# Diagonal conv weights loaded ready made, softmax operations in another order, mixed values ahead of the conv mean

## The chip, the cores and the metric

The kernel runs on all 8 cores of one Trainium2 chip (two dies of four cores). Each core computes its own rows; no core waits for another. The metric is the device time of the slowest core in microseconds.

## What is computed

One step of a hybrid encoder layer, in fp32: 2048 prompt rows and 32 sample rows of width 1024. One input projection feeds a causal depthwise convolution (31 taps over 512 channels, on a gated product) and sliding-window attention in chunks of 64 (8 query heads, 2 key heads, softmax with a sink). Both halves go through one output projection, a LayerNorm, a convolutional FFN and a gated embedding.

```python
c_in = u[..., :CONV_WIDTH] * jax.nn.sigmoid(u[..., CONV_WIDTH:])
c = _causal_dwconv(c_ext, conv_dw_w, conv_dw_b)        # 31 taps per channel
c = jax.nn.silu(_layer_norm(c, conv_ln_g, conv_ln_b))
...
m = jnp.maximum(jnp.max(scores, axis=-1, keepdims=True), s)
p = jnp.exp(scores - m)
return p / (jnp.sum(p, axis=-1, keepdims=True) + jnp.exp(s - m))
...
mix = jnp.concatenate([attn, c], axis=-1) @ w_out
h = _layer_norm(DEEPNORM_ALPHA * x + mix, ln1_g, ln1_b)
```

## The kernel before

Each core takes 256 prompt rows (with the rows before them that the convolutions and the window need) and 4 sample rows, channels on the partitions. All engines run programs written out by hand, one in order per engine, joined by semaphores; there is no scheduler.

**Weights.** They come in panels of 128x1024 fp32 (512 KB), in one order, through one DMA queue that SP issues. A panel lands in one of three `w_raw` buffers; ScalarE casts it to `w_hi` (L820), GpSimd subtracts `w_lo = w_raw - w_hi` (`low_part`, L461), and TensorE multiplies three times for each block: hi x hi, hi x lo, lo x hi (L508 to L510). SP issues panel n when the w_lo of panel n-3 is done. Panels 0 to 7 are gates and values of the convolution, 8 to 13 are k, v and the four q blocks, 14 and on the output projection, then the FFN. Small transfers are issued behind certain panels (`behind`, from L391): before, `ident` and `diag_w` behind panel 3, and `p_raw` behind panel 11.

**Convolution.** Of the four blocks of 128 channels, blocks 0 and 2 run on VectorE, tap by tap (L1091), block 1 half on ScalarE and GpSimd (18 taps) and half on VectorE (`rest_taps`, 13 taps), and block 3 on TensorE and VectorE: `PE_TAPS` taps as fp32 matmuls with diagonal 128x128 tiles `diag` (L536, `conv_taps`), the others as `late_taps` on VectorE. ScalarE makes the 16 tiles from `ident` and a column of `diag_w` (L930) after the cast of panel 3. The late taps wait for `g_pe`, a copy by ScalarE that stands after its cast of panel 13 (L950). `sample_conv` (L1220 to L1233) does the sample rows with small operations whose inputs are both in SBUF. `take_pe_conv` (L1140) joins block 3. `conv_mean` (L616) needs all four blocks and the sample rows.

**Attention.** Three units: units 0 and 1 hold 128 rows and 8 heads each, unit 2 the halo and sample rows (64 rows, 2 heads). For each, TensorE computes scores (L572 to L581), VectorE the maxima (`maxima`, L1172 to L1181), ScalarE the exponentials with their sums (`exps`, L871, L874), VectorE divides half by half (`divide`: `sden` L1187, `sinv` L1189, `prob` L1191), TensorE transposes (`turn`, L590), ScalarE copies (`take_turned`, L879), TensorE multiplies by the values (`mixed`, L602 to L607), ScalarE casts (`take_mixed`, L884) and VectorE forms the low part (`att_low`, L1197). The taps of `TAPS_BEFORE` fill TensorE between these. GpSimd's w_lo of panel 16 waits until the fourth `divide` (unit 1, second half) is done (`prob_done`), and ScalarE's casts of panels 18 and 19 stand after `take_mixed(2)`. The output projection starts when all three `att_low` are done.

```python
if n == REST_BEHIND + 1:
    pool.wait_ge(prob_done, HALVES.index((1, 1)) + 1)
low_part(n, panel_parts(n)[0])
```

After the conv mean VectorE centres, computes two small products of the FFN's state (`state_taps`, L1208 to L1212), scales, and the conv half of the projection follows.

Of the kernel before, what the change touches and what calls it, by code (L numbers as in the profile page):

```python
# [12 lines left out]
P = 128  # L13
# [106 lines left out]
UNITS = 3  # L120
# [3 lines left out]
TAPS_BEFORE = (4, 6, 2, 2, 2)  # L124
# [10 lines left out]
LATE = (10, 2, 2)  # L135
# [63 lines left out]
def build(nc, I, O):  # L199
# [25 lines left out]
    diag = place("diag", [PE_TAPS, P], offset=diag_base)  # L225
    assert PE_TAPS * P <= KB * QW
# [52 lines left out]
    diag_w = place("diag_w", [CONV_K])  # L279
# [13 lines left out]
    def prm(name, k=0, n=1):  # L293
# [81 lines left out]
    with nc.Block() as block:  # L375

        @block.sync
        def _(sp):
# [11 lines left out]
            def behind(n):  # L390
                if n == RS - 1:  # L391
                    sp.dma_start(par[:], I["par"]).then_inc(const_in, 16)
                if n == RS:
                    sp.dma_start(ident[:], I["ident"]).then_inc(ident_in, 16)
                    sp.dma_start(diag_w[:], I["diag_w"]).then_inc(ident_in, 16)
# [6 lines left out]
                if n == 9:  # L402
# [100 lines left out]
        def _(pe):  # L503
# [25 lines left out]
            def conv_taps(count):  # L529

                for k in range(conv_at[0], conv_at[0] + count):
                    if k == 0:
                        pe.wait_ge(diag_done, 1)
                        pe.wait_ge(g_pe_done, 1)
                        pe.wait_ge(conv_done, 2)
                    mm = pe.matmul(ps[:, CONV_BANK, 0:CW], diag[:, k, :], g_pe[:, k:k + CW], start=k == 0, stop=k == PE_TAPS - 1)  # L536
# [11 lines left out]
            def values_by_token(r):  # L548
# [243 lines left out]
        def _(act):  # L792
# [819 lines left out]
```

## Time and profile before

| | |
|---|---|
| time, median of two runs | 366.49 us (365.8 and 367.18) |
| profiled execution | 366.18 us; span of its slowest core 364.1 us |
| spans of the 8 cores | 358.6 to 364.1 us (core 4 the slowest) |
| busy, slowest core: TensorE, VectorE, ScalarE, GpSimd | 91%, 59%, 57%, 70% |
| mean granted TensorE clock, core 4 | 0.969 |
| chain that ended last, by engine | TensorE 67%, VectorE 13%, DMA 6%, ScalarE 5%, GpSimd 5% |

Engines are written PE (TensorE), DVE (VectorE), ACT (ScalarE), POOL (GpSimd) and SP. Times in rows are microseconds from the span's start; a row gives start, duration, engine, line, operation, output and inputs, and in brackets the idle time of the engine before it and what ended it. An fp32 matmul has two records. The granted clock is a share of 2.4 GHz; 0.50 is its lower level, 1.2 GHz.

### The profile page before, as it was taken

What the parts mean: (1) busy time and instruction counts of PE and PEld (TensorE: products, weight loads), DVE (VectorE), ACT (ScalarE), POOL (GpSimd) and SP (SyncE); (2) the same over time, 40 slices, a digit from 0 to 9 for tenths busy, and PEclk for the clock granted to TensorE, in tenths of its full rate; (3) what the DMA queues carried; (4) which work ended last, traced back from release to release, by engine and by line L of the source; (5) the groups of instructions that cost most, each with busy time, mean ns of one, the idle gap of its engine ahead of it and who ended that gap; (6) DMA issues with size and microseconds to landing.
All of it is one profiled execution on the core that took longest, in us unless ns stands there. A gap on an engine that the chain in (4) does not pass through costs nothing.

```text
span 364.1 us, 6572 instructions; the slowest of 8 cores (358.6 to 364.1 us)
## 1 busy us (share of the span) xinstructions
PE 329.6 (91%) x2546; PEld 320.0 (88%) x2546; DVE 215.5 (59%) x491; ACT 206.0 (57%) x372; POOL 256.2 (70%) x135
## 2 busy tenths in 40 slices
PE   0989997948899949999999999999999999999990
PEld 0989997734799949999999999999999999999980
DVE  1389969995776780677787777557566500001056
ACT  3584855462683892666776676657674533434133
POOL 2659999405528843688999998879879788788203
PEclk9999999995999988999999999999999999999996
DMA  7968645101325627266565665646655666555003
GB/s 166 280 177 228 215 119 172 61 0 52 109 74 172 175 63 213 66 189 209 183 204 197 202 207 183 203 144 221 183 170 165 186 191 185 173 166 172 2 0 118
DMA packets 20286, 56.38 MB, mean 155 GB/s; under 512 B 4128, under 2 KB 6688, under 8 KB 20256
## 3 DMA queue, kind: packets, MB, share of 16 engines
q1 hardware_dynamic: 20256, 55.97, 50.9%
q8 instruction: 20, 0.33, 0.4%
q14 instruction: 10, 0.08, 0.1%
HBM read 54.35 MB, written 1.72 MB: 154 GB/s over the span
## 4 chain that ended last, share of the span: by engine, by line
PE 67%; DVE 13%; DMA 6%; ACT 5%; POOL 5%; issue 1%; SPq 0%; DVEq 0%; ACTq 0%
PE ps L508 21%; PE ps L509 21%; PE ps L510 21%; DMA w_raw<-in_panels 6%; POOL w_lo L461 5%; DVE acc L1091 2%; ACT w_hi L820 2%; DVE ps L1238 1%; ACT diag L930 1%; PE ps L616 1%; DVE smx L1177 1%; DVE prob L1191 1%; DVE res L1477 1%; DVE turned L1151 1%; DVE u_part L1209 1%
## 5 line engine op out<-in xcount | busy, mean ns | idle before, releaser
L461 POOL TENSOR_TENSOR w_lo<-w_raw,w_hi 128x1024 fp32r<-128x1024 f32 (+2 forms) x102 | 235.8, 2322 | 84.8 <-ACT w_hi L820 65.4
L820 ACT CAST w_hi<-w_raw 128x1024 fp32r<-128x1024 f32 (+2 forms) x102 | 103.4, 1017 | 77.0 <-DMA w_raw<-in_panels 46.6
L508 PE MATMUL ps<-h_hi,w_hi 128*128 128x264 f32 (+1 forms) x416 | 119.2, 287 | 4.7 <-ACT ple L1000 2.7
L510 PE MATMUL ps<-h_hi,w_lo 128*128 128x264 f32 (+1 forms) x416 | 118.8, 286 | 0.0
L509 PE MATMUL ps<-h_lo,w_hi 128*128 128x264 f32 (+1 forms) x416 | 118.8, 286 | 0.0
L508 PEld LDWEIGHTS ps<-h_hi,w_hi 128*128 128x128 f32 x416 | 79.4, 191 | 5.1 <-issue 2.9
L509 PEld LDWEIGHTS ps<-h_lo,w_hi 128*128 128x128 f32 x416 | 79.5, 191 | 0.0
L510 PEld LDWEIGHTS ps<-h_hi,w_lo 128*128 128x128 f32 x416 | 79.0, 190 | 0.0
L508 PE MATMUL ps<-f_hi,w_hi 128*128 128x262 f32 x176 | 50.4, 287 | 0.0
L510 PE MATMUL ps<-f_hi,w_lo 128*128 128x262 f32 x176 | 50.0, 284 | 0.0
L509 PE MATMUL ps<-f_lo,w_hi 128*128 128x262 f32 x176 | 49.9, 284 | 0.0
L508 PE MATMUL ps<-x_hi,w_hi 128*128 128x320 f32 (+2 forms) x112 | 36.0, 322 | 11.8 <-DVE x_lo L1202 8.3
L509 PE MATMUL ps<-x_lo,w_hi 128*128 128x320 f32 (+2 forms) x112 | 35.6, 318 | 0.0
L510 PE MATMUL ps<-x_hi,w_lo 128*128 128x320 f32 (+2 forms) x112 | 35.5, 317 | 0.0
L1302 DVE SCALAR_TENSOR_TENSOR u_out<-ps,par,u_out 128x262 f32<-128x262 f32 x44 | 21.6, 491 | 22.6 <-ACT u_out L894 21.2
L894 ACT ACTIVATE u_out<-ps,par 128x262 f32<-128x262 f32 x44 | 25.0, 568 | 16.4 <-PE ps L510 16.2
L509 PEld LDWEIGHTS ps<-f_lo,w_hi 128*128 128x128 f32 x176 | 33.3, 189 | 0.1
L508 PEld LDWEIGHTS ps<-f_hi,w_hi 128*128 128x128 f32 x176 | 33.2, 189 | 0.1
L510 PEld LDWEIGHTS ps<-f_hi,w_lo 128*128 128x128 f32 x176 | 33.2, 188 | 0.0
L508 PEld LDWEIGHTS ps<-x_hi,w_hi 128*128 128x128 f32 x112 | 22.0, 197 | 12.5 <-issue 8.3
L1442 DVE TENSOR_TENSOR res<-res,ps 128x262 f32<-128x262 f32 x8 | 3.4, 428 | 48.8 <-PE ps L510 48.8
L1091 DVE SCALAR_TENSOR_TENSOR acc<-ps,par,acc 128x258 f32<-128x258 f32 x78 | 31.6, 475 | 0.0
(188 smaller groups left out, 499.2 us busy)
## 6 DMA issues: line engine op xcount, KB each, us to landing
w_raw<-in_panels SPq DMA_DIRECT2D x90, 512.0 KB, 4.3
w_raw<-in_panels SPq DMA_DIRECT2D x8, 384.0 KB, 3.9
x_raw<-in_xT SPq DMA_DIRECT2D x4, 320.0 KB, 7.4
out_y<-res SPq DMA_DIRECT2D x4, 262.0 KB, 2.4
w_raw<-in_panels SPq DMA_DIRECT2D x4, 256.0 KB, 7.1
x_raw<-in_xT SPq DMA_DIRECT2D x1, 384.0 KB, 6.8
p_raw<-in_pT SPq DMA_DIRECT2D x1, 262.0 KB, 4.7
cos<-in_cos SPq DMA_DIRECT2D x1, 208.0 KB, 4.5
```

The source lines that it names most:

```text
L461: pool.tensor_tensor(w_lo[:, n % WS, c], w_raw[:, n % RS, c], w_hi[:, n % WS, c].bitcast(F32), ALU.subtract).then_inc(w_lo_done, 1)
L508: pe.matmul(out, w_hi[:, sl, c], hi, start=first, stop=False)
L509: pe.matmul(out, w_hi[:, sl, c], lo, start=False, stop=False)
L510: return pe.matmul(out, w_lo[:, sl, c], hi, start=False, stop=last)
L616: mm = pe.matmul(ps[:, CONV_MEAN_BANK, 0:QW], mean4[:], cnv_raw[:, c, :], start=n == 0, stop=n == HB - 1)
L820: act.copy(w_hi[:, n % WS, c], w_raw[:, n % RS, c]).then_inc(w_hi_done, 1)
L894: act.activation(u_out[:, n % 2, half, :], ps[:, bank_of(e), 0:FW], ACT.Identity, bias=par[:, blk + 3:blk + 4], scale=par[:, blk:blk + 1]) ...
L930: ins = act.activation(diag[:, k, :], ident[:], ACT.Copy, scale=diag_w[:, k:k + 1])
L1091: ins = dve.scalar_tensor_tensor(src if last else dst, src, w, dst, ALU.mult, ALU.add)
L1151: own.step(dve.stream_shuffle(swapped, scaled_sin, SHUFFLE))
L1177: own.step(dve.tensor_reduce(top.rearrange("p (b h) -> p b h", h=src.shape[2]), src, AX.X, ALU.max))
L1302: own.step(dve.scalar_tensor_tensor(dst, src[:, 1:1 + FW], par[:, blk + 1:blk + 2], dst, ALU.mult, ALU.add))
```

## The change

`PE_TAPS` is 20 instead of 16, and `TAPS_BEFORE` has six entries. The diagonal tiles are built on the host and loaded: 16 of them (1024 KB) with `ident` behind panel 10 into the place of `diag`, four more (256 KB) behind panel 11 into `diag_more`, which shares its place with `p_lo`. ScalarE's 16 activations go, with `diag_w`. VectorE's late taps of block 3 are 11 instead of 15. The maxima of unit 2, the divides, the rest taps and the sample convolution stand in another order on VectorE, `exps(1, 1)` stands before the first copy on ScalarE, and on TensorE `mixed(0)` stands before two taps and `mixed(1)`, `mixed(2)` before `conv_mean`.

```diff
-TAPS_BEFORE = (4, 6, 2, 2, 2)
+TAPS_BEFORE = (4, 7, 3, 2, 2, 2)
...
-LATE = (10, 2, 2)
+LATE = (7, 2, 2)
+DIAG_MOST = 16
...
+    p_lo_base = at[0]
     p_lo = place("p_lo", [PB, FW], F32R)
+    diag_more = place("diag_more", [PE_TAPS - DIAG_MOST, P], offset=p_lo_base)
...
-                if n == RS:
-                    sp.dma_start(ident[:], I["ident"]).then_inc(ident_in, 16)
-                    sp.dma_start(diag_w[:], I["diag_w"]).then_inc(ident_in, 16)
...
+                if n == 10:
+                    sp.dma_start(ident[:], I["ident"]).then_inc(ident_in, 16)
+                    sp.dma_start(diag[:], I["diag"][:, 0:DIAG_MOST]).then_inc(diag_in, 16)
                 if n == 11:
+                    sp.dma_start(diag_more[:], I["diag"][:, DIAG_MOST:]).then_inc(diag_in, 16)
                     sp.dma_start(p_raw[:], I["pT"].rearrange("(b p) t -> p b t", p=P)).then_inc(p_in, 16)
...
                     if k == 0:
-                        pe.wait_ge(diag_done, 1)
+                        pe.wait_ge(diag_in, 32)
...
             turn(1, 0)
+            mixed(0)
             conv_taps(TAPS_BEFORE[4])
-            mixed(0)
             turn(1, 1)
             turn(2, 0)
-            conv_mean()
+            conv_taps(TAPS_BEFORE[5])
             mixed(1)
             mixed(2)
+            conv_mean()
...
-            act.wait_ge(ident_in, 32)
-            for k in range(PE_TAPS):
-                ins = act.activation(diag[:, k, :], ident[:], ACT.Copy, scale=diag_w[:, k:k + 1])
-            ins.then_inc(diag_done, 1)
...
             exps(1, 0)
+            exps(1, 1)
             take_turned(0, 0)
-            exps(1, 1)
...
             maxima(1)
+            maxima(2)
+            divide(0, 0)
+            divide(0, 1)
+            rest_taps(2)
+            divide(1, 0)
+            divide(1, 1)
             rest_taps(3)
-            divide(0, 0)
-            rest_taps(2)
-            divide(0, 1)
+            divide(2, 0)
             rest_taps(CONV_K - POOL_TAPS - 9)
             take_pool_conv()
-            divide(1, 0)
-            maxima(2)
             sample_conv()
-            divide(1, 1)
-            divide(2, 0)
+            att_low(0)
             take_pe_conv()
-            for u in range(UNITS):
-                att_low(u)
+            att_low(1)
+            att_low(2)
```

Three places show how the instructions stand. The lines of the changed kernel are 2 to 6 higher than those of before.

SP, the queue's issues from panel 3 (its row here is the panel ahead of `ident`) to the halo of x, before:

```order
L387 DMA w_raw<-in_panels 128x1024
L394 DMA ident<-in_ident 128x128
L395 DMA diag_w<-in_diag_w 128x31
L387 DMA w_raw<-in_panels 128x1024 x2
L398 DMA x_raw<-in_xT 128x8x96
```

SP, the issues from panel 10 to `p_raw`, in the changed kernel:

```order
L390 DMA w_raw<-in_panels 128x1024
L408 DMA ident<-in_ident 128x128
L409 DMA diag<-in_diag 128x2048
L390 DMA w_raw<-in_panels 128x1024
L411 DMA diag_more<-in_diag 128x512
L412 DMA p_raw<-in_pT 128x2x262
```

`ident` has moved from behind panel 3 to behind panel 10, and the two transfers of tiles stand ahead of panel 11 and of panel 12.

VectorE, from the sample convolution's products to the joining of block 3, before (`sden`, `sinv` and `prob` are one divide; 64 rows are unit 2):

```order
L1227 TENSOR_TENSOR smp_prod<-g_smp,par 128x4x31 x6
L1231 TENSOR_REDUCE cnv_raw<-smp_prod 128x4x6
L1233 TENSOR_TENSOR cnv_raw<-cnv_raw,par 128x4x6
L1187 TENSOR_TENSOR sden<-ssum,sesk 128x4
L1189 RECIPROCAL sinv<-sden 128x4
L1191 TENSOR_TENSOR prob<-ps,sinv 128x512
L1187 TENSOR_TENSOR sden<-ssum,sesk 64x2
L1189 RECIPROCAL sinv<-sden 64x2
L1191 TENSOR_TENSOR prob<-ps,sinv 64x256
L1140 TENSOR_TENSOR cnv_raw<-ps,cnv_raw 128x258
```

VectorE, from unit 2's divide to the same products, in the changed kernel:

```order
L1189 TENSOR_TENSOR sden<-ssum,sesk 64x2
L1191 RECIPROCAL sinv<-sden 64x2
L1193 TENSOR_TENSOR prob<-ps,sinv 64x256
L1093 SCALAR_TENSOR_TENSOR acc<-ps,par,acc 128x258 x3
L1093 SCALAR_TENSOR_TENSOR ps<-ps,par,acc 128x258
L1111 TENSOR_TENSOR ps<-ps,acc 128x258
L1137 TENSOR_TENSOR cnv_raw<-cnv_raw,ps 128x258
L1222 TENSOR_TENSOR g_smp<-g_tail,par 128x4x6
L1223 TENSOR_TENSOR g_smp<-g_tail,par 128x4x26
L1225 TENSOR_TENSOR g_smp<-g_smp,g_state 128x4x32
L1226 COPY g_smp<-g_state 128x4x4
L1229 TENSOR_TENSOR smp_prod<-g_smp,par 128x4x31 x6
```

The last divides of units 1 and 2 stood behind the sample convolution and now stand ahead of it, and four taps, their sum and the GpSimd part's addition lie between the last of them and the sample convolution.

TensorE, from the mixed values of unit 0 to those of unit 2, before (L590 transposes, L616 is the conv mean):

```order
L602 MATMUL ps<-prob_t,v_tok 64x256 x4
L590 MATMUL ps<-ident,prob 128x128 x4
L590 MATMUL ps<-ident,prob 128x64 x2
L616 MATMUL ps<-cnv_raw,mean_102 128x264 x4
L602 MATMUL ps<-prob_t,v_tok 64x256 x4
L605 MATMUL ps<-prob_t,v_tok 64x8
```

TensorE, the same part in the changed kernel (L541 taps, L607 mixed values, L621 the conv mean):

```order
L607 MATMUL ps<-prob_t,v_tok 64x256 x4
L541 MATMUL ps<-g_pe,diag_more 128x258 x2
L595 MATMUL ps<-ident,prob 128x128 x4
L595 MATMUL ps<-ident,prob 128x64 x2
L541 MATMUL ps<-g_pe,diag_more 128x258 x2
L607 MATMUL ps<-prob_t,v_tok 64x256 x4
L610 MATMUL ps<-prob_t,v_tok 64x8
L612 MATMUL ps<-prob_t,v_tok 64x24
L610 MATMUL ps<-prob_t,v_tok 64x8
L612 MATMUL ps<-prob_t,v_tok 64x24
L621 MATMUL ps<-cnv_raw,mean_102 128x264 x4
```

The conv mean has moved from ahead of the mixed values of units 1 and 2 to behind them, and two pairs of taps stand in between.

## Rows read from the trace of the kernel before

**Rows 1.** Chain of waits of core 4: start us, us, engine, tile, line
```profile
18.81 4.70 ACT diag L930 x16
...
24.52 7.12 POOL w_lo L461 x3
...
51.82 0.33 ACT g_pe L950
...
67.66 1.61 PE ps L581 x38
...
87.46 3.82 PE ps L616 x8
...
97.15 2.32 DVE u_part L1209
```

**Rows 2.** ScalarE's timeline, casts of panels 4 and 6: start us, us, instruction, idle before
```profile
23.41 1.03 ACT L820 CAST w_hi<-w_raw 128x1024 fp32r<-128x1024 f32 x1
...
27.14 1.05 ACT L820 CAST w_hi<-w_raw 128x1024 fp32r<-128x1024 f32 x1 [1.44 <-DMA w_raw<-in_panels]
```

**Rows 3.** W_raw's transfers issued from 14 to 16 us: panel 4
```profile
DMA to landing us min/median/max: 5.9/5.9/5.9
```

**Rows 4.** Stretches of core 4: stretch, length, busy of five engines, PEclk, DMA share, GB/s
```profile
4.00:18.00 14.00, 9.71 (x48) 9.54 (x48) 3.78 (x5) 7.08 (x11) 7.07 (x5) 1.00 0.99 266
36.00:46.00 10.00, 10.00 (x63) 9.95 (x62) 9.25 (x25) 7.85 (x14) 9.62 (x7) 1.00 0.67 202
```

**Rows 5.** VectorE's timeline, late taps, and the softmax stretch: start us, us, instruction
```profile
53.10 3.23 DVE L1091 SCALAR_TENSOR_TENSOR acc<-ps,par,acc 128x258 f32<-128x258 f32 x8
...
73.17 1.27 DVE L1091 SCALAR_TENSOR_TENSOR acc<-ps,par,acc 128x258 f32<-128x258 f32 x3
...
77.16 1.26 DVE L1091 SCALAR_TENSOR_TENSOR acc<-ps,par,acc 128x258 f32<-128x258 f32 x3
...
80.87 0.41 DVE L1177 TENSOR_REDUCE smx<-ps 64x2 f32<-64x256 f32 x1
...
81.61 0.18 DVE L1220 TENSOR_TENSOR g_smp<-g_tail,par 128x24 f32<-128x24 f32 x1
...
82.42 1.28 DVE L1227 TENSOR_TENSOR smp_prod<-g_smp,par 128x124 f32<-128x124 f32 x6
83.73 0.93 DVE L1231 TENSOR_REDUCE cnv_raw<-smp_prod 128x24 f32<-128x744 f32 x1
...
84.79 0.15 DVE L1187 TENSOR_TENSOR sden<-ssum,sesk 128x4 f32<-128x4 f32 x1
...
85.80 0.14 DVE L1187 TENSOR_TENSOR sden<-ssum,sesk 64x2 f32<-64x2 f32 x1
...
86.51 0.41 DVE L1140 TENSOR_TENSOR cnv_raw<-ps,cnv_raw 128x258 f32<-128x258 f32 x1
```

**Rows 6.** GpSimd's timeline, panels 16 to 19
```profile
85.96 4.65 POOL L461 TENSOR_TENSOR w_lo<-w_raw,w_hi 128x1024 fp32r<-128x1024 f32 x2 [18.07 <-DVE prob L1191]
94.64 4.74 POOL L461 TENSOR_TENSOR w_lo<-w_raw,w_hi 128x1024 fp32r<-128x1024 f32 x2 [4.03 <-ACT w_hi L820]
```

**Rows 7.** Tile u_out, the additions of two SBUF tiles: ns min/median/max
```profile
L1309 DVE TENSOR_TENSOR u_out<-u_out,u_add x22: 163/1194/1469, 149.8 to 265.5; 128x4 f32<-128x4 f32 x22
```

**Rows 8.** TensorE's timeline on core 5: four transposes, two taps, one mixed unit
```profile
79.63 0.66 PE L590 MATMUL ps<-ident,prob 128*128 128x128 f32 x4 [2.19 <-DVE prob L1191]
80.12 1.04 PE L536 MATMUL ps<-g_pe,diag 128*128 128x258 f32 x4
81.09 1.09 PE L602 MATMUL ps<-prob_t,v_tok 128*64 128x256 f32 x8
```

**Rows 9.** ScalarE's timeline, the mixed values of units 1 and 2
```profile
92.89 0.74 ACT L884 CAST mix_hi<-ps 128x512 fp32r<-128x512 f32 x3 [5.04 <-PE ps L602]
```

**Rows 10.** Stretch of core 4 around the conv mean; columns as in rows 4
```profile
82.00:92.00 10.00, 8.83 (x29) 4.99 (x29) 5.27 (x18) 2.21 (x7) 4.65 (x2) 0.50 0.19 61
```

**Rows 11.** TensorE's timeline, first output projection matmul
```profile
94.50 0.36 PE L508 MATMUL ps<-mix_hi,w_hi 128*128 128x264 f32 x1 [1.43 <-DVE att_lo L1197]
```

More of the change, by code:

```diff
@@ L224, in build @@
     sq = place("sq", [KB, QW])
-    diag = place("diag", [PE_TAPS, P], offset=diag_base)
-    assert PE_TAPS * P <= KB * QW
+    diag = place("diag", [DIAG_MOST, P], offset=diag_base)
+    assert DIAG_MOST * P <= KB * QW
     mix_hi = place("mix_hi", [KB, QW], F32R)
@@ L270, in build @@
     p_hi = place("p_hi", [PB, FW], F32R)
+    p_lo_base = at[0]
     p_lo = place("p_lo", [PB, FW], F32R)
+    diag_more = place("diag_more", [PE_TAPS - DIAG_MOST, P], offset=p_lo_base)
+    assert (PE_TAPS - DIAG_MOST) * P <= PB * FW
     u_state = place("u_state", [2 * FB, FHALO])
@@ L278, in build @@
     g_pe = place("g_pe", [GW])
-    diag_w = place("diag_w", [CONV_K])
     mean8 = place("mean8", [P])
@@ L304, in build @@
         sem(n) for n in ("x_hi_done", "x_lo_done", "p_hi_done", "p_lo_done", "u_add_done"))
-    gate_done, glu_done, tail_done, tap_ready, conv_done, pool_conv_done, smp_conv_done, diag_done, pe_sum_done, pe_conv_done = (
+    gate_done, glu_done, tail_done, tap_ready, conv_done, pool_conv_done, smp_conv_done, diag_in, pe_sum_done, pe_conv_done = (
         sem(n) for n in ("gate_done", "glu_done", "tail_done", "tap_ready", "conv_done",
-                         "pool_conv_done", "smp_conv_done", "diag_done", "pe_sum_done", "pe_conv_done"))
+                         "pool_conv_done", "smp_conv_done", "diag_in", "pe_sum_done", "pe_conv_done"))
     rot_done, v_done, vt_done, vtok_done, filled, s_done, neg_max, exp_done, prob_done, turn_done, probt_done, o_done, att_done = (
@@ L532, in conv_taps @@
                     if k == 0:
-                        pe.wait_ge(diag_done, 1)
+                        pe.wait_ge(diag_in, 32)
                         pe.wait_ge(g_pe_done, 1)
                         pe.wait_ge(conv_done, 2)
-                    mm = pe.matmul(ps[:, CONV_BANK, 0:CW], diag[:, k, :], g_pe[:, k:k + CW], start=k == 0, stop=k == PE_TAPS - 1)
+                    tile = diag[:, k, :] if k < DIAG_MOST else diag_more[:, k - DIAG_MOST, :]
+                    mm = pe.matmul(ps[:, CONV_BANK, 0:CW], tile, g_pe[:, k:k + CW], start=k == 0, stop=k == PE_TAPS - 1)
                     if k == PE_TAPS - 1:
@@ L553, in values_by_token @@
                     pe.wait_ge(cache_in, 16 * CACHES)
-                    pe.wait_ge(ident_in, 32)
+                    pe.wait_ge(ident_in, 16)
                 else:
@@ L1542, in blocks_of, with diagonals @@
     return v.reshape(-1, P).T
+def diagonals(rows):
+    tiles = np.zeros((P, len(rows), P), rows.dtype)
+    for p in range(P):
+        tiles[p, :, p] = rows[:, p]
+    return tiles
 def row_sinks(sinks):
@@ L1586 @@
             "ident": np.eye(P, dtype=np.float32),
-            "diag_w": w["conv_dw_w"][:, PE_BLOCK * P:PE_BLOCK * P + P].T, "cos": cos, "sin": sin,
+            "diag": diagonals(w["conv_dw_w"][0:PE_TAPS, PE_BLOCK * P:PE_BLOCK * P + P]), "cos": cos, "sin": sin,
             "kc": a["cache_attn_k"][0, 0].reshape(WINDOW, P).T, "vc": a["cache_attn_v"][0, 0].reshape(WINDOW, P).T,
```

## Prediction

> **What bounds the kernel now.** I read the page's chain of waits first, then the timelines of the stretch from 18 to 95 us on core 4, the slowest. From 136 us on, the chain is TensorE matmul after matmul, and the change touches nothing there; a gain or a loss arises before and is carried to the end. Three places matter.
>
> First, at 18.8 us ScalarE makes the 16 diagonal tiles, 4.70 us, and the chain goes through them into GpSimd's w_lo of panels 4 to 6 [rows 1]. Panel 4, issued at 14.3 us, had landed 5.9 us later, at 20.2, and its cast ran only at 23.41 [rows 2, 3]. GpSimd is from there nearly dense, and paces the panels up to ScalarE's g_pe copy at 51.8, for which VectorE waits to start its late taps [rows 1].
>
> Second, from g_pe to the first scores matmul at 67.66 the chain is VectorE: taps and rotations back to back. Eight late taps take 3.23 us, 0.394 us from one to the next [rows 1, 5].
>
> Third, the softmax stretch. VectorE is dense from 67.7 to 87.5; the conv mean on TensorE starts at 87.46 and takes 3.82 us, because the granted clock is 0.50 there, the lower of its two levels (1.2 GHz of 2.4) [rows 1, 10]. The mixed values of units 1 and 2 stand behind it, so ScalarE takes them at 92.89 and the first output projection starts at 94.50 [rows 9, 11].
>
> **A wait that the present order avoids.** VectorE's additions of two SBUF tiles (128x4 elements) take 163 ns at best, 1194 in the median and 1469 at most [rows 7], and u_part, 44 columns, stands 2.32 us in the chain at 97.15, ending where GpSimd's w_lo of panel 19 ends (94.64 + 4.74) [rows 1, 6]. I read this as: an operation of VectorE with two SBUF inputs waits until a running w_lo of GpSimd ends, and when two w_lo follow each other the second goes ahead of the next such operation. The late taps, with one input in PSUM, ran evenly beside the same work of GpSimd [rows 5]. Now, GpSimd stands still for 18.07 us, held by prob_done, and starts panels 16 and 17 only at 85.96, after VectorE's sample convolution [rows 5, 6].
>
> The Trainium skill, "SBUF — State Buffer", section "Who interferes with whom", has the same as a rule: such a VectorE operation contends with a GpSimd instruction that reads SBUF, by an exclusive lock, and the one that starts first keeps it for the whole instruction. By it the products below would wait as I count them; without it the change would be clean, as in the first rival.
>
> **The change, part by part.** I keep the old trace's times and shift them at the end.
>
> *Diagonal tiles.* The 4.70 us on ScalarE go. Panel 4 can be cast at 20.2 and its w_lo start when panel 3's ends, at 21.3, instead of 24.52: 3.2 us. Little of that survives. Panel 6's transfer is issued when panel 3's w_lo ends, which stays, and its cast waited for the transfer till 27.14 [rows 2]; so panel 6's w_lo starts at about 28.2 instead of 29.3, and the panels behind it about 1.1 us earlier. TensorE's short waits before it are not the limit, since VectorE bounds g_pe to scores.
>
> Against it, SP's queue gets 64 KB of ident and 1024 KB of tiles behind panel 10 and 256 KB behind panel 11, ahead of panels 11 to 13: 1.38 MB more in that stretch. At the 266 GB/s of the saturated start (DMA share 0.99) that is 5.2 us; between 36 and 46 us a third of 10 us is free, 3.3 us, and the rest spills behind 46 [rows 4]. Delay of panel 13: nothing, if gaps until 48 take it, to 1.9 us. I take 0.6, since GpSimd frees the buffers early enough to issue before the queue is empty. So g_pe comes 0.5 us earlier (bounds: 1.1 earlier, 0.8 later). The tiles' own landing costs nothing, since the first tap stands right ahead of the scores at 67.66.
>
> The Trainium skill, "DMA: Bandwidth & Descriptors", section "Queues, rings and completion order", says that each DMA engine consumes a ring's descriptors in order, so a panel cannot pass the tiles. By that alone the delay would be the upper bound, an estimate of 1.9 us.
>
> *Four taps less on VectorE* (10 late ones to 7 and one less at the end): 4 x 0.394 = 1.6 us in its dense stretch [rows 5]. Scores start 1.6 + 0.5 = 2.1 us earlier. Four taps more on TensorE cost 4 x 0.49 = 1.9 us (two taps from 80.12 to 81.09 at full clock, [rows 8]); they lie in front of transposes that wait for VectorE, and hide. Unhidden they would cost those 1.9 us.
>
> *New softmax order* (old times; the last score maximum of unit 1 is done at 73.17). Maxima of unit 2: 0.74 (80.87 to 81.61). Two divides of 1.01 each (84.79 to 85.80): 75.9. Two taps 0.8: 76.7. Two divides: 78.7 [rows 5]. ScalarE's fourth group of exps now runs ahead of a copy, so I let it be in time. But that fourth prob is the one which GpSimd waits for: panels 16 and 17 now run from 78.9 to 83.55 (4.65 us, [rows 6]), inside VectorE's work. Three taps follow to 79.9 (PSUM operands, no wait). Unit 2's divide begins with an addition of two SBUF tiles: it waits to 81.2, a loss of 1.3. Its 0.71 (85.80 to 86.51) end at 81.95. Four taps, their sum and the GpSimd part take 3.71 - 1.01 = 2.70 (77.16 to 80.87 less a divide): 84.65. The sample convolution begins, its six products 0.81 later (81.61 to 82.42), at 85.46, 0.2 us apart; the sixth starts at 86.46 [rows 5].
>
> Meanwhile unit 2's prob (done at 82.04) releases two transposes (0.25), two taps (0.97), the mixed unit 1 (1.09): 84.4 [rows 8]; mixed unit 2 ends within ScalarE's casts. From there ScalarE's three casts and panel 18's, to GpSimd's start, took 1.75 (92.89 to 94.64, [rows 6, 9]): GpSimd starts panel 18 at about 86.2, between the fourth product and the sixth. So moving the mixed values ahead brings forward the w_lo which VectorE then waits for. One product at least waits to 88.55; the reduction (0.93) follows; the bias addition, again two SBUF inputs, waits for panel 19 until 90.9. Then the attention low part and the TensorE sum, about 1.1 (the sum alone 0.41, [rows 5]): the conv mean starts at 92.15 instead of 87.46.
>
> *Mixed values ahead of it.* They no longer follow the mean: after it the projection starts at once. TensorE has then idled some 7 us; before, it waited less, and the clock was at 0.50 until 92, 4.5 us past the mean's start [rows 10]. I take the same: 3.82 for the mean and 0.35 for 0.7 us of projection at half rate. Projection: 92.15 + 3.82 + 0.4 = 96.4, against 94.50 [rows 11]: 1.9 later. What VectorE saves behind it (u_part's wait) I count at nothing, as TensorE is busy there; it bounds 0.4 of gain.
>
> *Sum:* -2.1 + 1.9 = -0.2. The profiled execution took 366.18 us (span 364.1 and 2.1 around it); the median of the two runs is 366.49, 0.1% above. Prediction 366.0.
>
> **Rivals.**
> *Clean order.* If GpSimd comes to panel 18 after the sixth product, only the bias addition waits, to 88.55: mean at 89.8, projection at 94.0, total -2.6: 363.6. After 87.8, nothing waits: mean at 88.9, -3.5: 362.7; if the clock also holds through the mean, 2.2 less: 360.4. For it: my two paths meet within 0.3 us. Against: both start from the same prob, so a shift of one moves the other. Only with unit 2's divide unstalled as well (1.3) does it pass 2%: 359.1.
>
> *Queue late (slower).* The 1.38 MB hold panel 13, and with it g_pe. If the gaps take none, the delay is 5.2 less the 1.1 gained: 4.1; scores 2.5 later; 366.2 + 2.5 + 1.9 = 370.6. It decides as soon as g_pe comes later than now: every microsecond of it is one of the total. For it: no wait of 36 to 46 us shows the queue free for long. Against: a share of 0.67 is no full queue.
>
> *Diagonal tiles without effect.* If panel 6 sets the pace alone and the queue eats the 1.1, only the taps remain: -1.6 + 1.9 = +0.3, 366.5.
>
> *Two products caught* instead of one: the reduction starts behind panel 19, 1.2 later: 367.2. I count this to the forecast.
>
> **How the numbers follow.** Forecast with one or two products caught 0.50; tiles without effect 0.10; clean order 0.27; queue late 0.13. The range takes the forecast's cases (366.0, 367.2) with g_pe's bounds (0.6 lower, 1.3 higher), most of the clean order (down to 361) and the milder half of the queue's: 361.0 to 368.5. Faster by over 2% (under 359.2) needs a clean order, a held clock and no stalled divide: 0.05. Slower by over 2% (over 373.8) only a queue worse than counted: 0.02. Within 2%, about what a measurement of this kernel can tell from no change: 0.93.
>
> **What would show it.** Right: g_pe near 51.3; scores near 65.6; GpSimd's panels 16 and 17 within VectorE's softmax work; unit 2's small addition lasting over 1 us; a product and the bias addition of 2 us each; a gap of several us on TensorE ahead of a conv mean at clock 0.50. Wrong: products of 0.28 throughout, a mean that starts before 87.5 less the shift, or g_pe behind 51.8.

## The result, and the profile after

The changed kernel takes 370.48 us (median of 11 runs), the kernel before beside it 366.45: the ratio is 1.0125, 95% interval [1.0103, 1.0146]. The profiled execution took 370.08 us, with a span of 367.9 on core 2, its slowest. The forecast of 366.0, and its range up to 368.5, were too low. (Some executions of either kernel ran at a low granted clock on some or all cores: the ratios compare executions at one clock alone, so that 1.0125 is not the quotient of the two medians; of the runs below, b_order2, a_gpe3 and a_tiles16_hold give a ratio at the low clock, and of a_mean_first, b_order, a_gpe, a_gpe2, b_gpe, b_gpe2, a_gpe_hold and a_gpe_hold2 only the rows are used.)

The chain of waits of the changed kernel, core 2 (start us, us, engine, tile, line), answers to [rows 1]:

```profile
41.07 9.88 DMA w_raw<-in_panels
...
51.02 1.05 ACT w_hi L826
...
54.50 0.33 ACT g_pe L952
...
69.77 1.54 PE ps L586 x38
...
82.00 1.28 DVE sden L1189
...
87.33 3.44 DVE smp_prod L1229 x6
...
91.79 1.13 issue
...
94.08 3.86 PE ps L621 x8
```

A transfer of a panel now stands in the chain, then ScalarE's casts, and g_pe at 54.50 instead of 51.82. The diagonal tiles are gone from it, as the change meant. Further down stand the three waits that the prediction had named: unit 2's small addition, a product, the bias addition (inside the 1.13 of "issue"). u_part, 2.32 us in the chain before, is gone.

ScalarE's timeline, casts of panels 11, 12, 13 and 14 around the g_pe copy (answers to [rows 2]):

```profile
46.97 1.06 ACT L826 CAST w_hi<-w_raw 128x1024 fp32r<-128x1024 f32 x1 [3.78 <-DMA w_raw<-in_panels]
...
51.02 1.05 ACT L826 CAST w_hi<-w_raw 128x1024 fp32r<-128x1024 f32 x1 [2.27 <-DMA w_raw<-in_panels]
...
52.71 1.05 ACT L826 CAST w_hi<-w_raw 128x1024 fp32r<-128x1024 f32 x1
...
54.37 0.44 ACT L952 COPY g_pe<-ps 128x320 f32<-128x320 f32 x1
54.92 1.05 ACT L826 CAST w_hi<-w_raw 128x1024 fp32r<-128x1024 f32 x1
```

Panel 13 is not waited for any more: it is panel 12 that comes late, and 13 queues behind its cast. The landing of panel 12, issued at 41.07 (answers to [rows 3]), and the stretches of core 2 (columns as in [rows 4]):

```profile
DMA to landing us min/median/max: 9.9/9.9/9.9
```

```profile
36.00:46.00 10.00, 10.00 (x63) 9.95 (x62) 9.96 (x27) 5.40 (x9) 9.92 (x8) 1.00 0.88 261
46.00:56.00 10.00, 9.95 (x70) 9.69 (x68) 4.28 (x11) 6.67 (x12) 7.97 (x8) 1.00 0.55 181
61.50:65.00 3.50, 3.50 (x18) 3.50 (x18) 3.36 (x13) 1.86 (x3) 3.50 (x4) 0.52 0.54 185
```

From 36 to 46 us the queue moves 261 GB/s instead of 202: 59 GB/s for 10 us, 0.6 MB of the 1.38 MB more. The rest spills behind 46. The landings come in the order of issue: tiles 45.1 (35.4 + 9.7), panel 11 at 46.9 (38.7 + 8.2), the four further tiles 48.4, panel 12 at 51.0. From 61.5 to 65 TensorE's granted clock is 0.52, its lower level; ahead of that it had waited twice:

```profile
57.22 0.66 PE L564 MATMUL ps<-ident,v_ext 128*128 128x128 f32 x4 [1.26 <-ACT v_ext L859]
60.11 0.39 PE L512 MATMUL ps<-x_hi,w_hi 128*128 128x264 f32 x1 [2.24 <-DVE k_ext L1156]
```

VectorE's timeline at the late taps and in the softmax stretch (answers to [rows 5]), then GpSimd's panels 16 to 19 (answers to [rows 6]):

```profile
54.92 0.55 DVE L1097 TENSOR_SCALAR acc<-ps,par 128x258 f32<-128x258 f32 x1 [5.66 <-ACT g_pe L952]
...
79.72 0.15 DVE L1189 TENSOR_TENSOR sden<-ssum,sesk 128x4 f32<-128x4 f32 x1
...
81.91 1.36 DVE L1189 TENSOR_TENSOR sden<-ssum,sesk 64x2 f32<-64x2 f32 x1
...
87.33 3.43 DVE L1229 TENSOR_TENSOR smp_prod<-g_smp,par 128x124 f32<-128x124 f32 x6
90.80 0.93 DVE L1233 TENSOR_REDUCE cnv_raw<-smp_prod 128x24 f32<-128x744 f32 x1
91.76 1.24 DVE L1235 TENSOR_TENSOR cnv_raw<-cnv_raw,par 128x24 f32<-128x24 f32 x1
```

```profile
80.89 4.67 POOL L465 TENSOR_TENSOR w_lo<-w_raw,w_hi 128x1024 fp32r<-128x1024 f32 x2 [11.65 <-DVE prob L1193]
88.20 4.76 POOL L465 TENSOR_TENSOR w_lo<-w_raw,w_hi 128x1024 fp32r<-128x1024 f32 x2 [2.63 <-ACT w_hi L826]
```

Unit 2's addition of two columns lasts 1.36 us where unit 1's of four lasted 0.15, and ends at 83.27, where panel 16 ends (80.89 and half of 4.67). The six products last 3.43 instead of 1.28; GpSimd's panel 18 runs from 88.20 to 90.6. The bias addition ends at 93.0, with panel 19. TensorE, the conv mean and the first projection matmul (answers to [rows 10, 11]):

```profile
94.08 3.86 PE L621 MATMUL ps<-cnv_raw,mean 128*128 128x264 f32 x8 [7.45 <-DVE cnv_raw L1142]
97.37 0.80 PE L512 MATMUL ps<-mix_hi,w_hi 128*128 128x264 f32 x1
```

TensorE stood idle 7.45 us ahead of the mean, and the mean takes 3.86 us, as at the lower clock before. The projection follows it at once.

All cores, from their timelines (S is the first scores matmul; the last column is from it to the first projection matmul):

| core | 0 | 1 | 2 | 3 | 4 | 5 | 6 | 7 |
|---|---|---|---|---|---|---|---|---|
| S before | 67.20 | 65.94 | 66.61 | 65.67 | 67.66 | 66.28 | 67.58 | 66.77 |
| S after | 64.74 | 67.93 | 69.70 | 69.03 | 69.02 | 67.23 | 68.09 | 65.33 |
| g_pe to S, before | 15.97 | 15.95 | 15.97 | 15.97 | 15.95 | 15.97 | 15.96 | 15.97 |
| g_pe to S, after | 14.52 | 15.34 | 15.33 | 15.31 | 15.34 | 15.33 | 15.31 | 14.53 |
| S to projection, before | 26.90 | 25.78 | 25.67 | 24.11 | 26.84 | 25.75 | 25.44 | 25.76 |
| S to projection, after | 27.66 | 27.66 | 27.67 | 27.67 | 27.67 | 27.66 | 27.67 | 27.64 |

On the slowest core the 3.8 us more of span are 2.04 up to the scores (67.66 to 69.70), 0.83 from there to the projection and 0.9 behind it (269.6 to 270.5). This last part is within the spread of the cores: from the projection to the end of the span it is 268.8 to 270.9 us on the eight before and 269.2 to 270.5 after.

### The profile page after: what moved, and what is told of

It reads as the page before. It is cut to its first block, busy times and chain, and to the rows that moved or that the text cites. A ratio compares the mean times of both kernels' runs of the same rounds, so it can differ in the third digit from the quotient of the medians.

```text
span 367.9 us, 6570 instructions; the slowest of 8 cores (362.2 to 367.9 us)
## 1 busy us (share of the span) xinstructions
PE 331.7 (90%) x2554; PEld 324.2 (88%) x2554; DVE 222.2 (60%) x487; ACT 201.0 (55%) x356; POOL 257.1 (70%) x135
## 4 chain that ended last, share of the span: by engine, by line
PE 72%; DVE 9%; DMA 8%; POOL 5%; ACT 3%; issue 1%; SPq 0%; DVEq 0%; ACTq 0%
PE ps L512 23%; PE ps L513 22%; PE ps L514 22%; DMA w_raw<-in_panels 8%; POOL w_lo L465 5%; ACT w_hi L826 2%; DVE acc L1093 1%; PE ps L621 1%; DVE ps L1240 1%; DVE smp_prod L1229 1%; DVE prob L1193 1%; DVE smx L1179 1%; DVE res L1480 1%; ACT ps L1028 1%; POOL x_lo L487 0%
## 5 line engine op out<-in xcount | busy, mean ns | idle before, releaser
L512 PE MATMUL ps<-x_hi,w_hi 128*128 128x320 f32 (+2 forms) x112 | 37.3, 333 | 10.9 <-DVE x_lo L1204 7.9
L514 PE MATMUL ps<-x_hi,w_lo 128*128 128x320 f32 (+2 forms) x112 | 36.8, 328 | 0.0
L513 PE MATMUL ps<-x_lo,w_hi 128*128 128x320 f32 (+2 forms) x112 | 36.7, 328 | 0.0
L512 PEld LDWEIGHTS ps<-x_hi,w_hi 128*128 128x128 f32 x112 | 23.3, 208 | 11.5 <-issue 7.8
L1093 DVE SCALAR_TENSOR_TENSOR acc<-ps,par,acc 128x258 f32<-128x258 f32 x74 | 30.0, 478 | 0.0
```

What stands on the lines that cost most here:

```text
L512: pe.matmul(out, w_hi[:, sl, c], hi, start=first, stop=False)
L513: pe.matmul(out, w_hi[:, sl, c], lo, start=False, stop=False)
L514: return pe.matmul(out, w_lo[:, sl, c], hi, start=False, stop=last)
L1093: ins = dve.scalar_tensor_tensor(src if last else dst, src, w, dst, ALU.mult, ALU.add)
```

## The experiments

Two theories. **Queue:** the tiles hold panels 11 to 13, ScalarE casts in order, and the g_pe copy behind these casts starts VectorE's late taps. **Collision:** VectorE's operations on two SBUF tiles wait for GpSimd's w_lo of panels 16 to 19. The rival to both: the new order on TensorE is what costs, and the tiles are hidden.

**The tiles alone in the kernel before (b_tiles).**

```diff
+                if n == 10:
+                    sp.dma_start(ident[:], I["ident"]).then_inc(ident_in, 16)
+                    sp.dma_start(diag[:], I["diag"]).then_inc(diag_in, 16)
...
-            for k in range(PE_TAPS):
-                ins = act.activation(diag[:, k, :], ident[:], ACT.Copy, scale=diag_w[:, k:k + 1])
```

> The kernel before with one part of the change alone: its 16 diagonal tiles loaded (1024 KB behind panel 10) instead of made on ScalarE; taps and orders as before. Theory (queue): the 1024 KB hold panels 11 to 13, g_pe comes some 2 us later on the slowest core (four fifths of the bytes that delayed it by 2.7), the scores with it, and the time rises by 1.5 to 2.5 us to about 368.5. Rival (the tiles are hidden): g_pe 0 to 1 us earlier from the 4.7 us that ScalarE saves, time 365.5 to 366.5.

367.64 us against 365.40: ratio 1.0059, interval [1.0037, 1.0081], 2.2 us. On the slowest core (7) of its trace, the casts of panels 11 to 13 and g_pe:

```profile
47.22 1.05 ACT L819 CAST w_hi<-w_raw 128x1024 fp32r<-128x1024 f32 x1 [3.14 <-DMA w_raw<-in_panels]
49.99 1.05 ACT L819 CAST w_hi<-w_raw 128x1024 fp32r<-128x1024 f32 x1 [0.98 <-DMA w_raw<-in_panels]
51.67 1.04 ACT L819 CAST w_hi<-w_raw 128x1024 fp32r<-128x1024 f32 x1
53.34 0.44 ACT L945 COPY g_pe<-ps 128x320 f32<-128x320 f32 x1
```

The latest g_pe before came at 51.71. From g_pe to the scores it is 15.9 to 16.0 us on four cores, as before, and 16.2 to 16.5 on the four where TensorE's granted clock was 0.86 from 56 to 68 us. The stretch from scores to projection is 24.1 to 25.8 us, as before. So the load by itself loses, and what ScalarE saves (4.70 us) is worth less than the queue's delay.

**GpSimd held until the sample convolution is done (a_hold).**

```diff
-                    pool.wait_ge(prob_done, HALVES.index((1, 1)) + 1)
+                    pool.wait_ge(smp_conv_done, 1)
```

> The changed kernel with GpSimd's w_lo of panel 16 held until the sample convolution is done, instead of until the fourth divide. Theory (collision): VectorE's additions and products of two SBUF tiles wait for GpSimd's running w_lo; of the 27.7 us from scores to projection 1.2 (unit 2's small addition, 1.36 instead of 0.15), 2.1 (a product, 3.43 instead of 1.28 for six) and 1.1 (the bias addition, 1.24 instead of 0.18) are that wait. Here the three last 0.15, 1.28 and 0.18, the mean starts at about scores + 20 instead of + 24.4, the projection at about + 24, and the time falls by about 4 us to 366.5. Rival (the stretch is longer because the mean stands behind the mixed values and TensorE does four taps more): the stretch stays at 27 or more, the time at 370.

365.78 us against 365.40: ratio 0.9984, interval [0.9959, 1.0009]; beside the 1.0125 of the changed kernel 1.4% less. VectorE and GpSimd on core 7:

```profile
86.35 1.28 DVE L1229 TENSOR_TENSOR smp_prod<-g_smp,par 128x124 f32<-128x124 f32 x6
...
88.63 0.18 DVE L1235 TENSOR_TENSOR cnv_raw<-cnv_raw,par 128x24 f32<-128x24 f32 x1
```

```profile
88.89 6.98 POOL L465 TENSOR_TENSOR w_lo<-w_raw,w_hi 128x1024 fp32r<-128x1024 f32 x3 [20.41 <-DVE cnv_raw L1235]
```

The waits are gone, the mean starts 19.95 us behind the scores (69.94 to 89.89) instead of 24.38, and the projection 22.4 to 23.2 on all cores instead of 27.7. The order of VectorE and TensorE is the same in both, so what that order costs it costs through the collision. Without it the stretch is shorter than the 24.1 to 26.9 of the kernel before, with the four taps more on TensorE in it: they hide, as forecast.

**The conv mean ahead of the mixed values again (a_mean_first).**

```diff
+            conv_mean()
             mixed(1)
             mixed(2)
-            conv_mean()
```

> The changed kernel with the conv mean ahead of the mixed values of units 1 and 2 again, as in the kernel before; all else as changed. Theory (it is GpSimd's panels 18 and 19, brought forward by the mixed values, that catch the product and the bias addition, and panels 16 and 17 that catch unit 2's small addition): the six products last 1.28 and the bias addition 0.18, unit 2's small addition still 1.36; the mean starts about 3.2 us earlier (scores + 21.2 instead of 24.4), but the mixed values, casts and low parts come behind it (7.0 us from mean to projection, as before), so the projection comes at scores + 28 and the time stays at 370 to 371. Rival (panels 16 and 17 or something else catch the products): the products stay at 3.4.

Its rows, VectorE and GpSimd on core 0:

```profile
78.04 1.35 DVE L1189 TENSOR_TENSOR sden<-ssum,sesk 64x2 f32<-64x2 f32 x1
83.45 1.28 DVE L1229 TENSOR_TENSOR smp_prod<-g_smp,par 128x124 f32<-128x124 f32 x6
85.73 0.18 DVE L1235 TENSOR_TENSOR cnv_raw<-cnv_raw,par 128x24 f32<-128x24 f32 x1
```

```profile
77.02 4.67 POOL L465 TENSOR_TENSOR w_lo<-w_raw,w_hi 128x1024 fp32r<-128x1024 f32 x2 [11.01 <-DVE prob L1193]
94.57 4.74 POOL L465 TENSOR_TENSOR w_lo<-w_raw,w_hi 128x1024 fp32r<-128x1024 f32 x2 [12.88 <-ACT w_hi L826]
```

As expected: panels 18 and 19, which ScalarE casts behind the mixed values, now come at 94.57, and the products and the bias addition run clean; panel 16 still catches unit 2's addition. The mean starts 21.15 us behind the scores (65.84 to 86.99), but the projection 27.6 to 28.6: what the stall gives back goes to the mixed values behind the mean.

**The new order alone in the kernel before (b_order, repeated as b_order2).** VectorE's, ScalarE's and TensorE's order as in the change, with 16 tiles made on ScalarE; the last two taps stand one by one where the change has two and two.

> The kernel before with the new order alone (VectorE's softmax order, the exps ahead of the copy, the mixed values ahead of the conv mean); 16 tiles made on ScalarE and no tile transfer, so 15 late taps on VectorE as before. Theory (collision): scores at 65.7 to 67.7 as before, then the same three waits (1.36, 3.43, 1.24), the mean at scores + 24.4 at the lower clock, the projection at scores + 27.7 on every core, where before it came at scores + 24.1 to 26.9: 0.8 us more on the core that was slowest, 1.9 on the median core, time 366.5 to 367.5 (the kernel before beside it at 365.4). Rival (the new order gains by itself and only the tiles lose): the time falls below before.

In this run the scores came at 65.4 to 69.4 and the projection 28.6 to 28.7 us behind them. In b_gpe and b_gpe2 (below), which keep the old order and whose granted clock was as low, that stretch is 24.1 to 27.0. The run again:

> The kernel before with the new order alone, once more (its first run fell on a chip whose clock was low throughout; there the fourth and fifth product were caught, 5.57 us for six, the bias addition ran clean, and the projection came at scores + 28.7 on every core). Theory (collision): the same waits here, scores at 65.7 to 67.7, projection at scores + 28.7 instead of 24.1 to 26.9, time 2 to 3 us above the kernel before. Rival (the new order gains by itself): below it.

Ratio 1.0134, interval [1.0108, 1.0160], some 5 us where 2 to 3 were expected. The products in the second run and GpSimd's panels 18 and 19, core 2:

```profile
85.24 5.57 DVE L1228 TENSOR_TENSOR smp_prod<-g_smp,par 128x124 f32<-128x124 f32 x6
...
91.81 0.18 DVE L1234 TENSOR_TENSOR cnv_raw<-cnv_raw,par 128x24 f32<-128x24 f32 x1
```

```profile
85.67 4.80 POOL L461 TENSOR_TENSOR w_lo<-w_raw,w_hi 128x1024 fp32r<-128x1024 f32 x2 [2.20 <-ACT w_hi L821]
```

Here two products are caught, one by panel 18 and one by panel 19, and the bias addition is free: 4.3 us of waiting instead of 3.2, the projection at scores + 28.6 to 29.0. So at that clock the new order by itself makes the kernel slower; no run shows its time at the usual clock.

**The tiles later (a_tiles15; with the hold a_tiles15_hold; behind panel 16 a_tiles16_hold, repeated as a_tiles16_hold2).**

```diff
                 if n == 10:
                     sp.dma_start(ident[:], I["ident"]).then_inc(ident_in, 16)
-                    sp.dma_start(diag[:], I["diag"][:, 0:DIAG_MOST]).then_inc(diag_in, 16)
...
-                    sp.dma_start(diag_more[:], I["diag"][:, DIAG_MOST:]).then_inc(diag_in, 16)
...
+                if n == 15:
+                    sp.dma_start(diag[:], I["diag"][:, 0:DIAG_MOST]).then_inc(diag_in, 16)
+                    sp.dma_start(diag_more[:], I["diag"][:, DIAG_MOST:]).then_inc(diag_in, 16)
```

> The changed kernel with both transfers of tiles issued behind panel 15 instead of panels 10 and 11. Theory (queue): in the changed kernel panels 11 to 13 land 8.2, 9.9 and 7.3 us after their issue, behind 1.28 MB of tiles, so ScalarE's cast of panel 13 and the g_pe copy behind it come at 54.37 instead of 51.7 on the slowest core. Then here panels 11 to 13 land in 4 to 5 us, g_pe comes at 50 to 51 on the slowest core, the scores 14.5 us behind it (TensorE not stopped ahead of its q blocks) at about 65, and the time falls by 4 us to about 366.5. The stretch from scores to projection stays 27.7 us. Rival (the tiles are hidden; the loss lies in the new order of the softmax and of TensorE): g_pe moves by under 1 us, the time stays within 1 us of 370.5.

> The changed kernel with both edits: the tiles issued behind panel 15, and GpSimd's panel 16 held until the sample convolution is done. If queue and collision are two separate losses on one path, the gains add up: about 4 + 4 us, time about 362.5, below the kernel before. If one hides behind the other, no more than the better of the two single edits, about 366.

a_tiles15 has ratio 1.0107, interval [1.0067, 1.0147]: hardly a gain, and not the 4 us expected. g_pe did come at 48.9 to 50.9, yet the scores only 14.8 to 17.5 us behind it. ScalarE and TensorE on core 6:

```profile
63.34 1.04 ACT L827 CAST w_hi<-w_raw 128x1024 fp32r<-128x1024 f32 x1 [2.58 <-DMA w_raw<-in_panels]
64.30 0.58 ACT L867 COPY v_tok<-ps 128x512 f32<-128x512 f32 x1
```

```profile
65.02 0.41 PE L565 MATMUL ps<-ident,v_ext 128*128 128x128 f32 x2 [2.89 <-ACT v_tok L867]
```

The delay has moved to panel 16, and another copy that the scores need stands behind its cast. With the hold the ratio is 0.9947, interval [0.9920, 0.9975], at 363.88 us, 1.4 more than expected. One panel further on:

> The changed kernel with the hold, and the tiles issued behind panel 16 instead of 15. With the tiles behind panel 15 ScalarE waited 2.6 to 3.5 us for panel 16 and the copy of v_tok behind it held TensorE's last transposes until 63.7 to 64.9 on the slower cores. Behind panel 16 it is panel 17 that comes late, and nothing that the scores need stands behind its cast: scores at 64 to 65.5 unless the tiles themselves land after 63.5 (issue at about 56.5, 7 us for 1.8 MB), then 65 to 66.5. Projection 22.3 to 23.3 us behind; time 360.5 to 362.5. If the scores still come at 67 to 69 on some cores, the copy behind the cast was not the cause.

Ratio 0.9971, interval [0.9944, 0.9998]. TensorE, dense and on six cores at a granted clock of 0.81 up to 61 us, set the scores itself, at 65.4 to 67.7. Again:

> The changed kernel with the hold and the tiles issued behind panel 16, once more: in its first run the granted clock was 0.81 where TensorE was dense and TensorE itself set the scores (66 to 67.7). At the usual clock: scores at 64 to 66 on every core, projection 22.3 to 23.3 us behind, time 360.5 to 362.5, below the 363.9 of the same kernel with the tiles behind panel 15. If the clock is as low as there, 0.3% below the kernel before again.

Now it is the tiles themselves that come late; on core 5 of a_tiles16_hold2 the first taps, which stand ahead of the scores, wait for them:

```profile
65.70 3.25 PE L542 MATMUL ps<-g_pe,diag 128*128 128x258 f32 x8 [3.38 <-DMA diag_more<-in_diag]
```

The scores come at 62.5 on the best core and 68.9 on the worst; ratio 0.9997, interval [0.9975, 1.0020], so the time expected was missed.

**The g_pe copy ahead of the late casts (a_gpe to a_gpe4; in the kernel before b_gpe and b_gpe2).**

```diff
+            act.wait_ge(tail_done, PE_BLOCK + 1)
+            act.copy(g_pe[:], ps[:, IN_BANK["a", PE_BLOCK], 0:GW]).then_inc(g_pe_done, 1)
             casts_behind(("gate", 3))
             casts_behind(("a", 3))
-            act.wait_ge(tail_done, PE_BLOCK + 1)
-            act.copy(g_pe[:], ps[:, IN_BANK["a", PE_BLOCK], 0:GW]).then_inc(g_pe_done, 1)
```

> The changed kernel with ScalarE's g_pe copy moved from behind its cast of panel 13 to ahead of the cast of panel 12; the tiles stay behind panels 10 and 11. Theory (the late panels cost only through the copy that stands behind their casts): g_pe comes at 47 to 49, VectorE starts its late taps right behind its other taps (about 49.3 on the slowest core, 5.6 us earlier), until the next limit, which is the copy of v_tok behind the cast of panel 16 (64.1, then transposes and four taps): scores at about 66 to 66.5 instead of 69.7, time about 367. TensorE does not fall to 0.50 ahead of its q blocks. Rival (TensorE itself needs panels 12 and 13 later than they come): scores within 1 us of 69, time 370.

> The kernel before with the same one move of the g_pe copy. VectorE idles 1.3 to 2.9 us for that copy there (2.85 on the slowest core), so all cores start their late taps at about 49.4 and the scores come at about 65.2 instead of 67.66 on the slowest: time about 364, 2 us below before. If the copy was not what VectorE waited for, nothing changes: 365.4.

> The changed kernel with the g_pe copy ahead of the cast of panel 12, once more (in the first run the clock of one die was low throughout). There g_pe came at 44.7 to 49.0, VectorE no longer idled ahead of its late taps, and on an undisturbed core TensorE was dense from 50 to 66 with the scores at 65.2. So now TensorE's projections are the limit: scores at 63 to 66.3, time about 367, 3.5 below the changed kernel and above the kernel before by the collision.

> The kernel before with the one move of the g_pe copy, once more. VectorE idled 1.3 to 2.9 us for that copy, so the scores come at 64.7 to 66 on all cores instead of 65.7 to 67.7, and the time falls by 1 to 2 us against the kernel before.

> The changed kernel with the g_pe copy ahead of the cast of panel 12, once more for a time at the usual clock. If the tiles in the queue cost only through the copies that stand behind ScalarE's casts: VectorE starts its late taps at 48 to 50 on every core, scores at 63 to 66.5 instead of 64.7 to 69.7, time about 367. If the late panels hold TensorE by themselves: scores at 68 to 69 on the slowest core, time 369 to 370.

In these five TensorE, on half of the cores or more at a granted clock of 0.81, is busy with hardly a gap up to the scores and sets their start itself (63 to 69 us), so they decide little. The gains expected of b_gpe and b_gpe2 did not show (scores at 64.7 to 69.3), and a_gpe3 has the ratio 1.0085, interval [1.0062, 1.0108], above what was expected and below the changed kernel's 1.0125. Once more:

> The changed kernel with the g_pe copy ahead of the cast of panel 12, once more for a time at the usual clock: scores at 63 to 66.5 on every core instead of 64.7 to 69.7, time about 367 (half a per cent above the kernel before, where the changed kernel was 1.25% above). If the late panels hold TensorE by themselves: scores at 68 to 69 on the slowest core and 1% above. If the clock is low again, TensorE sets the scores and the run does not tell the two apart.

In the trace of a_gpe4 cores 0, 1, 4 and 5 had a mean granted clock of 0.968 to 0.972, and one execution had 0.966 to 0.971 on all eight: 365.92 us, the kernel before beside it 365.41. That is a single time. On core 5, casts of panels 11 to 13 around the copy, and VectorE:

```profile
45.20 1.05 ACT L826 CAST w_hi<-w_raw 128x1024 fp32r<-128x1024 f32 x1 [3.10 <-DMA w_raw<-in_panels]
46.88 0.43 ACT L950 COPY g_pe<-ps 128x320 f32<-128x320 f32 x1
49.49 1.05 ACT L826 CAST w_hi<-w_raw 128x1024 fp32r<-128x1024 f32 x1 [2.19 <-PE ps L514]
51.18 1.05 ACT L826 CAST w_hi<-w_raw 128x1024 fp32r<-128x1024 f32 x1
```

```profile
48.29 0.43 DVE L1115 TENSOR_TENSOR cnv_raw<-ps,acc 128x258 f32<-128x258 f32 x1
48.75 0.55 DVE L1097 TENSOR_SCALAR acc<-ps,par 128x258 f32<-128x258 f32 x1
```

The tiles stand where the change put them, and panel 12, issued at 40.6, again takes 8.8 us to land (at 49.4, where its cast begins, though the row names a matmul); but VectorE no longer idles, and the scores start at 63.3 to 64.9 on those four cores instead of 64.7 to 69.7. The late panels cost through the copy behind their casts.

**Both repairs (a_gpe_hold, a_gpe_hold2, a_gpe_hold3).** The copy ahead, and GpSimd held.

> The changed kernel with the g_pe copy ahead of the cast of panel 12 and GpSimd's panel 16 held until the sample convolution is done. Both losses gone: scores at 66 to 66.5, projection 23.2 us behind them (as measured with the hold alone), time about 362.5; a third limit that neither edit touches would show as a time above 364.

> The changed kernel with the g_pe copy ahead of the cast of panel 12 and the hold of GpSimd's panel 16 until the sample convolution is done, once more. Scores at 63 to 66.3, projection 22.3 to 23.3 us behind them, span about 270 us more: 359 to 360, time about 362, below the kernel before by 1%. If the longer first part was all that the hold had gained against (core by core), the time stays at the 365 of the hold alone.

In these two the scores came at 63.4 to 68.2, where TensorE again set them, and the projection 22.7 to 23.7 behind them. The third:

> Both repairs of the changed kernel, tiles where the change puts them: the g_pe copy ahead of the cast of panel 12, and GpSimd's panel 16 held until the sample convolution is done. At the usual clock the copy alone gave scores at 63.3 to 64.9 on the undisturbed cores and one time of 365.9 with all cores at clock 0.967; the hold alone took 4.4 us from the stretch behind the scores. If queue and collision are two separate losses, both go: scores 63 to 65.5, projection 22.3 to 23.6 behind, time 361 to 362.5, about 1% below the kernel before. If one of them was only cover for the other, 364 or more.

363.04 us against 366.94: ratio 0.9895, interval [0.9877, 0.9913]. That is 1.05% below the kernel before, and by the two ratios (0.9895 / 1.0125) an estimated 2.3% below the changed one. VectorE on core 4, the slowest, and a wait of TensorE there:

```profile
79.43 0.14 DVE L1189 TENSOR_TENSOR sden<-ssum,sesk 64x2 f32<-64x2 f32 x1
83.64 1.27 DVE L1229 TENSOR_TENSOR smp_prod<-g_smp,par 128x124 f32<-128x124 f32 x6
85.91 0.18 DVE L1235 TENSOR_TENSOR cnv_raw<-cnv_raw,par 128x24 f32<-128x24 f32 x1
```

```profile
57.22 1.09 PE L564 MATMUL ps<-ident,v_ext 128*128 128x128 f32 x4 [1.92 <-ACT v_ext L859]
```

The scores start at 63.4 to 67.2, the projection 22.4 to 23.7 behind them. Queue and collision were two losses on one path. The collision goes wholly, the queue's delay in the main: the late panel 12 still reaches TensorE through v_ext, another of ScalarE's copies behind its casts. On core 4 TensorE waited 1.92 us for it, had a granted clock of 0.66 from 56 to 61 us and came to the scores at 67.2 instead of the 65.5 expected at most; the time is 0.5 us above its expected range.

## Why the prediction was wrong

**The step that failed** is the queue's term: "Delay of panel 13: nothing, if gaps until 48 take it, to 1.9 us. I take 0.6", and with it "g_pe comes 0.5 us earlier (bounds: 1.1 earlier, 0.8 later)". Measured: 2.66 later on the slowest core (51.71 to 54.37) and 1.8 on the mean of the eight (50.7 to 52.5). The working read a DMA share of 0.67 as 3.3 us of free time. The stretch from 36 to 46 took up 0.6 MB more, 2.2 us of the 5.2 at the 266 GB/s of [rows 4]; so about 3 us spilled, not 1.9. And it looked at panel 13, while panel 12, issued 2 us behind the last tiles, was the one that waited (9.9 us against 5.1 before). The 1.1 us gained by ScalarE did arrive, up to panel 10 (cast at 40.1 on the mean core against 41.1); the tiles then took it back. b_tiles shows the load without the new order, with four fifths of the bytes and after what ScalarE saves: 2.2 us.

**The scores** were to start 1.6 us earlier by four taps less. Where TensorE kept its clock (cores 0 and 7) it is 1.44; on the other six 0.6, since TensorE, waiting for VectorE's rotation behind the late g_pe, fell to its lower level ahead of the q blocks (granted clock 0.86 from 56 to 68 us). The prediction had "TensorE's short waits before it are not the limit, since VectorE bounds g_pe to scores"; on these cores TensorE was the limit, and that 0.8 us was in no term. In this trace the two cores with the earliest g_pe kept their clock. But core 3 of a_hold kept it too, with g_pe at 52.61, so a late g_pe does not bring the fall by itself.

**One core stood for eight.** The sum was made on the slowest core's numbers. The scores' start spread over 2.0 us before and 5.0 after; the mean core lost 0.9 there, the slowest 2.0, and the slowest one is the time.

**Right was the softmax stretch up to the end of the mean**, with its mechanism and nearly its sizes. The mean was forecast at scores + 24.5 (92.15 - 67.66); it came at 24.38, on every core. Unit 2's addition lost 1.2 (forecast 1.3), one product 2.15 and the bias addition 1.06, and the mean ran at the lower clock, 3.86. The hold takes the three waits away; the mean put back ahead of the mixed values takes away those of panels 18 and 19 alone, so that "moving the mixed values ahead brings forward the w_lo which VectorE then waits for" is shown. The Trainium skill, "SBUF — State Buffer", section "Who interferes with whom", states this exclusion for two SBUF inputs against GpSimd; the trace agrees (unit 2's addition takes 0.14 us in the kernel before and 1.36 here). The mean ended at scores + 28.2 (94.08 + 3.86 - 69.70), forecast 28.3. The projection, though, was forecast at scores + 28.7 (96.4 - 67.66) and came at 27.67: its first row starts 3.29 us behind the mean's, where the sum had 3.82 and 0.4 one after the other. So the stretch grew by 0.83 us between the slowest cores instead of 1.9 (the median over the eight cores did grow by 1.9, from 25.76 to 27.67).

**The rivals.** The clean order (0.27) needed GpSimd to come to panel 18 a little later: at 88.20, when the sixth product was due at 88.3 (87.33 + 5 x 0.2). It missed by 0.1 us, and on every core alike (panel 18 starts 0.87 us behind the first product on all eight), as the prediction had argued: both start from the same prob. "Queue late" (0.13) gave 370.6, and 370.5 was measured, but its parts do not agree singly: g_pe 2.7 later instead of 4.1, the scores 2.0 instead of 2.5, from there to the projection 0.8 more instead of 1.9, and 0.9 behind the projection, which is no more than the cores differ by. That the total agreed is luck. It decided as it said, as soon as g_pe came later than before. Its chance was too small: against it stood only that "a share of 0.67 is no full queue", and a mean share over 10 us says nothing of the moment in which a megabyte is put ahead of the next panel. The Trainium skill's "DMA: Bandwidth & Descriptors", section "Queues, rings and completion order", states that each DMA engine consumes a ring's descriptors in order; the landings here agree, 45.1, 46.9, 48.4 and 51.0 us in the order of issue, and by that rule the prediction's upper bound was the nearer value.

Open remain what decides on which cores TensorE falls to its lower level, and whether the copy alone helps the kernel before at the usual clock.

## What to carry to other kernels

A large transfer in a shared queue costs what is issued behind it: count its bytes at the rate of the full queue, take off only what the next stretch can really move more, and follow the late panel through the in-order engine to whatever copy stands behind its cast. Moving that copy, not the transfer, was the better repair here; moving the transfer only chose another victim. When work is put ahead so that a wait ends sooner, ask what the released engine (here GpSimd) will then run beside, and hold it where the collision ends.

## What was not expected of the hardware

On core 2 TensorE's granted clock was 0.52, its lower level, from 61.5 to 65 us, after waits of 1.26 and 2.24 us in an otherwise dense stretch. On the six cores that fell in this way the wait for the rotation was 2.13 to 2.45 us, on cores 0 and 7, which stayed at 1.00, 1.59 and 1.53. The length of one wait does not settle it, however: core 0 of b_tiles waited 2.82 us and core 3 of a_hold 2.44, and both stayed at 1.00 from 56 to 68 us, while core 4 of a_gpe_hold3 fell with a longest wait of 1.92.

And of two w_lo in a row each lets just one of VectorE's waiting operations through: in b_order2 one product ended with panel 18 and the next with panel 19, 5.57 us for six products of 0.2.
